# Second pass of a PEER block on 8 cores: the places of the expert_v rows follow a measured load of partition groups instead of a fixed rotation

## The edit

- The list's entries go to places in steps of four partitions instead of eight (`place_no`).
- GpSimd makes two tables: a 128 x 128 matrix with 256 where row and column lie in the same group of four, twice side by side (`members_twice`), and a row of levels (`level_row`).
- VectorE counts per partition the `expert_v` rows of the first pass and the alone picks of the second (`add_load`). TensorE sums these for the eight partitions that form a group (two groups of four that lie 64 apart), adds the level and, per slot, counts the alone picks up to each partition (`loads`). The places are put in order of load plus level (`rank_rows`, `load_row`, `number_places`, `place_row`), and for each slot VectorE writes a 128 x 128 matrix that takes the n-th alone pick to the n-th place of that order (`move_rows`).
- `place_all` and `turn_weights` use these matrices in place of the rotation. `note_alone` and one small multiplication in `weights` go.

```diff
@@ -49,6 +49,7 @@
 LISTS = 2
 LISTED = LISTS * P
 ROW_AT, ROW_STEP = PK + 32, PK + 32
+PLACE_AT, MEMBERS = 64, 4
 PE_DOTS = (4, 9)
 MASK_AT = [P * (TOP * k - k * (k - 1) // 2) for k in range(TOP + 1)]
 
@@ -226,6 +227,11 @@
             act_u = sb(late, "act_u", [P, QUADS, TOP])
             act_g = sb(late, "act_g", [P, QUADS, TOP])
             spread = sb(late, "spread", [P, QUADS, TOP, OWN])
+            members_twice = sb(late, "members_twice", [P, 2, P])
+            load = sb(late, "load", [P, 2, 2])
+            rank_col = sb(late, "rank_col", [P, 1])
+            place_of = sb(late, "place_of", [P, 1])
+            row_rank = sb(late, "row_rank", [P, TOP])
         PS = ctx.enter_context(nc.psum_tensor("PS", [P, 8, BLK], F32))
 
         ident = const[:, C_ID:C_ID + P]
@@ -285,9 +291,12 @@
         prod_left = ev[:, 1, 64:192].rearrange("p (c s t) -> p c s t", c=2, s=LISTS)
         prod_piece = ev[:, 1, 192:288].bitcast(B16).rearrange("p (s c t) -> p s c t", s=LISTS, c=PARTS)
         list_spread = ev[:, 1, 288:352].rearrange("p (s t) -> p s t", s=LISTS)
+        level_row = spread[:, 1, 0:P // OWN, :].rearrange("p k t -> p (k t)")
         list_mask = same[:, 0:LISTS * TOP * P].rearrange("p (s c) -> p s c", s=LISTS)
         u_turned = same[:, 2 * TOP * P:6 * TOP * P].bitcast(F32).rearrange("p (s c) -> p s c", s=LISTS)
         half_turned = [t[:].rearrange("p k c -> p (k c)").bitcast(F32) for t in (hot_a, hot_b)]
+        moved = [same[:, MASK_AT[TOP] - 2 * 8 * P:MASK_AT[TOP]].bitcast(F32).rearrange("p (k c) -> p k c", k=8),
+                 merged_t[:, 8 * P:].rearrange("p (k c) -> p k c", k=8)]
         own_token = same[:, 6 * TOP * P:6 * TOP * P + 2 * TOP * PARTS * OWN].bitcast(F32)
 
         raw_landed = [sem(f"raw_landed{i}") for i in range(RAW)]
@@ -472,8 +482,18 @@
 
             pool.wait_ge(hm_lo, 1)
             pool.wait_ge(x2_sq, 4)
-            pool.iota(place_no[:], [[P, LISTS], [1, P // LANES], [P // LANES, LANES]], base=0, channel_multiplier=0,
+            pool.iota(place_no[:], [[P, LISTS], [1, P // MEMBERS], [P // MEMBERS, MEMBERS]], base=0, channel_multiplier=0,
                       allow_small_or_imprecise_dtypes=True).then_inc(tables_set, 1)
+            pool.memset(load[:], 0.0).then_inc(upto_set, 1)
+            pool.memset(members_twice[:], 256.0).then_inc(upto_set, 1)
+            pool.wait_ge(upto_set, 4)
+            pool.affine_select(members_twice[:], members_twice[:], [[0, 2], [-MEMBERS, P // MEMBERS], [0, MEMBERS]], ALU.is_ge, 0.0,
+                               base=0, channel_multiplier=1).then_inc(upto_set, 1)
+            pool.wait_ge(upto_set, 5)
+            pool.affine_select(members_twice[:], members_twice[:], [[0, 2], [MEMBERS, P // MEMBERS], [0, MEMBERS]], ALU.is_ge, 0.0,
+                               base=MEMBERS - 1, channel_multiplier=-1).then_inc(upto_set, 1)
+            pool.iota(level_row, [[64 * 256 + 64, 2], [MEMBERS, P // 2 // MEMBERS], [16 * 256 + 1, MEMBERS]], base=0, channel_multiplier=0,
+                      allow_small_or_imprecise_dtypes=True).then_inc(upto_set, 1)
             pool.iota(iota_k, [[1, PK]], base=0, channel_multiplier=0, allow_small_or_imprecise_dtypes=True
                       ).then_inc(tables_set, 1)
             pool.iota(scan_row[:, PK:PK + 1], [[0, 1]], base=-PK, channel_multiplier=1, allow_small_or_imprecise_dtypes=True
@@ -1205,11 +1225,31 @@
                     mm = pe.matmul(PS[:, 2, n * P:(n + 1) * P], list_name[:, n:n + 1].to_broadcast([P, P]), ident, start=True, stop=True)
                 mm.then_inc(list_mm, 1)
 
+            def loads():
+
+                pe.wait_ge(load_set, 1)
+                pe.wait_ge(upto_set, 7)
+                for i in range(2):
+                    for by in (0, P // 2 // LANES):
+                        pe.matmul(PS[:, 3, 0:2], rotated(members_twice, by), load[:, i, :], start=(i == 0 and by == 0), stop=False)
+                pe.matmul(PS[:, 3, 0:2], level_row, ident[:, 0:2], start=False, stop=True)
+                pe.matmul(PS[:, 3, PLACE_AT:PLACE_AT + TOP], upto[:, 0, :], alone, start=True, stop=True).then_inc(load_mm, 1)
+
+            def load_row():
+
+                pe.wait_ge(load_set, 2)
+                pe.matmul(PS[:, 3, 2 * P:3 * P], rank_col[:].to_broadcast([P, P]), ident, start=True, stop=True).then_inc(load_mm, 1)
+
+            def place_row():
+
+                pe.wait_ge(load_set, 3)
+                pe.matmul(PS[:, 3, P:2 * P], place_of[:].to_broadcast([P, P]), ident, start=True, stop=True).then_inc(load_mm, 1)
+
             def place_all():
 
-                pe.wait_ge(flagged, 5)
+                pe.wait_ge(moved_set, TOP)
                 for k in range(TOP):
-                    mm = pe.matmul(PS[:, 1, 2 * k:2 * k + 2], rotated(ident_twice, k), choice[:, 1, k, :], start=True, stop=True)
+                    mm = pe.matmul(PS[:, 1, 2 * k:2 * k + 2], moved[k // 8][:, k % 8, :], choice[:, 1, k, :], start=True, stop=True)
                 mm.then_inc(placed_all, 1)
 
             def turn_own(i):
@@ -1282,7 +1323,7 @@
                 pe.wait_ge(weights_set, g // 2 + 1)
                 pe.wait_ge(act_set, g // 2 + 1)
                 for k in range(4 * g, 4 * g + 4):
-                    mm = pe.matmul(PS[:, 4 + g, (k % 4) * OWN:(k % 4 + 1) * OWN], rotated(ident_twice, k), w_diag[:, k, :],
+                    mm = pe.matmul(PS[:, 4 + g, (k % 4) * OWN:(k % 4 + 1) * OWN], moved[k // 8][:, k % 8, :], w_diag[:, k, :],
                                    start=True, stop=True)
                 mm.then_inc(w_turned, 1)
 
@@ -1334,6 +1375,9 @@
             list_out()
             values(0, 2)
             values(0, 3)
+            loads()
+            load_row()
+            place_row()
             place_all()
             list_products()
             name_columns(1)
@@ -1750,8 +1794,7 @@
                                               act_g[:, a, half], ALU.mult, ALU.mult))
                 left = gate[:, a, 1, half]
                 if a:
-                    step(dve.tensor_tensor(looked[:, half], left, alone[:, half], ALU.mult))
-                    dve.tensor_tensor(w_diag[:, half], looked[:, half].unsqueeze(2).to_broadcast([P, 8, OWN]),
+                    dve.tensor_tensor(w_diag[:, half], left.unsqueeze(2).to_broadcast([P, 8, OWN]),
                                       diag.unsqueeze(1).to_broadcast([P, 8, OWN]), ALU.mult).then_inc(weights_set, 1)
                 for c in range(PARTS):
                     step(dve.tensor_copy(piece[:, half, c], left))
@@ -1834,6 +1877,7 @@
 
                 at = slice(4 * g, 4 * g + 4)
                 if g == 0:
+                    dve.tensor_scalar(choice[:, 1], name[:, 1, :].unsqueeze(2).to_broadcast([P, TOP, 2]), -float(EXPERTS), None, ALU.add)
                     dve.wait_ge(list_mm, 5)
                     step(dve.tensor_copy(list_rows, PS[:, 2, 0:LISTED]))
                 for k in range(4 * g, 4 * g + 4):
@@ -1843,12 +1887,32 @@
                 dve.scalar_tensor_tensor(eidx[:, 1, at], listed_slot[:, at], float(EXPERTS), name[:, 1, at], ALU.mult, ALU.add
                                          ).then_inc(flagged, 1)
 
-            def note_alone():
-
-                dve.tensor_scalar(choice[:, 1, :, 1], listed_slot, -1.0, 1.0, ALU.mult, ALU.add)
-                dve.tensor_scalar(alone, listed_slot, -1.0, 1.0, ALU.mult, ALU.add)
-                dve.scalar_tensor_tensor(choice[:, 1, :, 0], listed_slot, float(EXPERTS), name[:, 1, :], ALU.mult, ALU.add
-                                         ).then_inc(flagged, 1)
+            def add_load():
+
+                dve.wait_ge(upto_set, 3)
+                dve.tensor_reduce(load[:, 0, 0:1], last[:, 0, :], AX.X, ALU.add)
+                step(dve.tensor_scalar(alone, listed_slot, -1.0, 1.0, ALU.mult, ALU.add))
+                dve.tensor_reduce(load[:, 1, 0:1], alone, AX.X, ALU.add).then_inc(load_set, 1)
+
+            def rank_rows():
+
+                dve.wait_ge(load_mm, 1)
+                dve.tensor_tensor(row_rank[:], PS[:, 3, PLACE_AT:PLACE_AT + TOP], alone, ALU.mult)
+                dve.tensor_copy(rank_col[:], PS[:, 3, 0:1]).then_inc(load_set, 1)
+
+            def number_places():
+
+                dve.wait_ge(load_mm, 2)
+                dve.tensor_scalar(often, PS[:, 3, 2 * P:3 * P], rank_col[:], None, ALU.is_le, ALU.add, accum_out=place_of[:]
+                                  ).then_inc(load_set, 1)
+
+            def move_rows():
+
+                dve.wait_ge(load_mm, 3)
+                dve.wait_ge(merge_turned, 4)
+                for k in range(TOP):
+                    dve.tensor_scalar(moved[k // 8][:, k % 8, :], PS[:, 3, P:2 * P], row_rank[:, k:k + 1], None, ALU.is_equal
+                                      ).then_inc(moved_set, 1)
 
             def mask_lists():
 
@@ -1861,7 +1925,8 @@
             def keep_all():
 
                 dve.wait_ge(placed_all, 1)
```

(9 more changed lines are left out.)

## The computation

```python
def peer(x, w_q, sub_keys, expert_u, expert_v):
    ...
    e_idx = (jnp.take_along_axis(i1, pos // P_TOPK, axis=-1) * P_KEYS
             + jnp.take_along_axis(i2, pos % P_TOPK, axis=-1))
    g = jax.nn.softmax(best, axis=-1)
    ...
        u = expert_u[eb]
        act = jax.nn.gelu(jnp.einsum('thkd,td->thk', u, xb).astype(jnp.float32), approximate=False)
        return jnp.einsum('thk,thkd->td', (gb * act).astype(xb.dtype), expert_v[eb])
    ...
x = x + peer(rms_norm(x, norm2_w), w_peer_q, sub_keys, expert_u, expert_v)
```

## Baseline

| | before |
|---|---|
| median of 3 runs | 715.5 us (713.17 to 721.95) |
| profiled execution, its own time | 713.88 us |
| its span on the slowest core (core 7) | 712.1 us |
| spans of all cores | 698.4 to 712.1 us |
| granted TensorE clock, mean of a core | 0.880 to 0.907 |
| HBM read, slowest core | 245.97 MB, 346 GB/s over the span |

### Profiler output for the unedited kernel

One profiled execution on the slowest core, in us unless ns is written; L12 is line 12 of the kernel. 1 busy time (PEld: TensorE's weight loads), 2 busy tenths in 40 slices (PEclk: granted clock), 3 DMA queues, 4 the chain that ended last, 5 costly groups with the idle time before them and its releaser, 6 DMA issues.

```text
span 712.1 us, 8796 instructions; the slowest of 8 cores (698.4 to 712.1 us)
## 1 busy us (share of the span) xinstructions
PE 598.7 (84%) x3012; PEld 410.7 (58%) x3012; DVE 591.1 (83%) x880; ACT 452.0 (63%) x629; POOL 121.3 (17%) x95
## 2 busy tenths in 40 slices
PE   2799899999888989999888998998759789892555
PEld 1667688778656756679764455443336774392320
DVE  3899798898998999889769888888789898689800
ACT  2777977686868888978778777787646841041000
POOL 1000000010010000000010000000074584488610
PEclk9999999999999999999879888999979658787697
DMA  8999999999999999999999999999999999899992
GB/s 256 338 312 341 344 338 343 328 340 344 340 341 327 322 345 343 344 331 338 339 336 348 328 338 341 341 344 331 335 336 344 342 315 334 291 331 338 340 319 110
DMA packets 34220, 233.10 MB, mean 327 GB/s; under 512 B 5650, under 2 KB 5666, under 8 KB 5866
## 3 DMA queue, kind: packets, MB, share of 16 engines
q1 hardware_dynamic: 24048, 174.34, 72.4%
q0 software_dynamic: 9968, 58.13, 24.3%
q10 hardware_dynamic: 160, 0.07, 0.1%
HBM read 245.97 MB, written 0.26 MB: 346 GB/s over the span
## 4 chain that ended last, share of the span: by engine, by line
PE 37%; DMA 25%; DVE 24%; issue 6%; ACT 6%; DVEq 0%; POOLq 0%; SPq 0%; POOL 0%; ACTq 0%
DMA raw<-in_units 14%; DVE wlo L1371 10%; PE PS L880 6%; DMA raw<-in_expert_u,eidx 5%; PE PS L881 5%; PE PS L890 4%; DMA gx<-in_expert_v,vidx 4%; PE PS L891 4%; ACT whi L536 3%; PE PS L935 3%; PE PS L1294 2%; PE PS L875 2%; DVE raw L1731 2%; PE PS L877 2%; PE PS L876 2%
## 5 line engine op out<-in xcount | busy, mean ns | idle before, releaser
L1371 DVE TENSOR_TENSOR wlo<-raw,whi 128x1024 fp32r<-128x1024 f32 x328 | 389.7, 1234 | 38.6 <-ACT whi L536 18.5
L536 ACT ACTIVATE whi<-raw 128x1024 fp32r<-128x1024 f32 x328 | 333.8, 1053 | 100.4 <-DMA raw<-in_units 30.5
L880 PE MATMUL PS<-whi,xt 128*128 128x512 f32 x288 | 122.2, 424 | 10.8 <-DVE wlo L1371 10.4
L881 PE MATMUL PS<-wlo,xt 128*128 128x512 f32 x288 | 115.9, 403 | 0.0
L880 PEld LDWEIGHTS PS<-whi,xt 128*128 128x128 f32 x288 | 55.6, 193 | 31.3 <-DVE wlo L1371 13.9
L881 PEld LDWEIGHTS PS<-wlo,xt 128*128 128x128 f32 x288 | 55.7, 193 | 9.3
L890 PE MATMUL PS<-whi,heads_t 128*64 128x512 f32 x128 | 58.7, 458 | 2.8 <-DVE wlo L1371 2.7
L891 PE MATMUL PS<-wlo,heads_t 128*64 128x512 f32 x128 | 54.9, 429 | 0.0
L935 PE MATMUL PS<-const,ev 64*128 64x32 f32 (+2 forms) x272 | 36.8, 279 | 14.6 <-ACT ev L631 10.6
L935 PEld LDWEIGHTS PS<-const,ev 128*128 128x128 f32 (+1 forms) x272 | 35.0, 196 | 24.1 <-ACT ev L631 14.1
L1731 DVE SCALAR_TENSOR_TENSOR raw<-raw,xw 128x2048 f32<-128x2048 f32 x16 | 36.3, 2286 | 6.5 <-DMA raw<-in_expert_u,eidx 6.4
(11 more groups left out here) (386 smaller groups left out, 932.8 us busy)
## 6 DMA issues: line engine op xcount, KB each, us to landing
raw<-in_units SPq DMA_DIRECT2D x164, 1024.0 KB, 12.5
xs<-in_x_seq SPq DMA_DIRECT2D x2, 1024.0 KB, 9.2
raw<-in_expert_u,eidx POOLq DMA_INDIRECT x17, 21.3
x<-in_x_own POOLq DMA_DIRECT2D x1, 256.0 KB, 8.1
out<-ev SPq DMA_DIRECT2D x1, 256.0 KB, 2.1
raw<-in_expert_v,vidx POOLq DMA_INDIRECT x14, 14.7
gx<-in_expert_u,eidx POOLq DMA_INDIRECT x9, 16.5
gx<-in_expert_v,vidx POOLq DMA_INDIRECT x9, 24.1
```

The costliest lines, as they stand in the source:

```text
L536: act.activation(whi[:, u % HI, :], raw[:, n % RAW, (u % 2) * HW:(u % 2 + 1) * HW], ACT.Copy).then_inc(hi_made, 1)
L880: pe.matmul(PS[:, b % 2, :], x, vh, start=first, stop=False)
L881: mm = pe.matmul(PS[:, b % 2, :], x, vl, start=False, stop=last)
L1371: dve.tensor_tensor(wlo[:, u % LO, :], raw[:, n % RAW, (u % 2) * HW:(u % 2 + 1) * HW], whi[:, u % HI, :].bitcast(F32), ALU.subtract).then_ ...
```

## Forecast, written ahead of the run

The prediction took the kernel to be bound by the gathers, with an uneven tail worth up to 6.7 us. Expecting most of that and no added work reaching the end, it summed 715.5 - 5 = 710.5 us, range 705.5 to 716.

## Timing with the edit

The kernel now needs 0.91% more time.

The changed kernel takes 722.8 us (median of 23 runs, 717.0 to 742.8) against 714.9 us for the kernel before on the same chips (23 runs, 710.3 to 732.4). The ratio is 1.0091, with a 95% interval of 1.0068 to 1.0115: about 0.9% slower.

What follows compares the result with a forecast made beforehand.

Steps and rivals of the forecast that it cites:

- the new order takes most of the tail: End of the gathers, from 694 us: sharing the remaining load evenly gains up to 6.7 us, most of it expected.
- strongest way to the other side: Late list products and dots hold buffers, DMA engines run dry, groups aren't the engines': 720 us; no chance of its own.
- place_all moves back by 6 us and list_products with it. The queue of gathers then has over 20 us of work in it, so this should not reach the end.: After the first pass: both start later, place_all by 6 us, but over 20 us of queued gathers keeps this from the end.
- the small products: After the first pass's values at 620.8 us: nine products with three trips to VectorE add about 3 us.
- The price for the 16 matrices: VectorE's 16 writes of 128 x 128 before the dots: estimated 0.22 us each, 3.5 us together.
- the dots: VectorE's dots, first at 624.79 us before the change: expected to start near 627, about 2 us late.
- the prediction's sum: Whole kernel: 715.5 - 5 = 710.5 us.
- The other cores have tails of their own: Cores other than the slowest: 0.4 us and more below it, with tails the prediction could not see.

## Looking back

### Why the prediction was wrong

The prediction was 710.5 us, 5 us below the kernel before, with a range up to 716. The change measured 722.8 us, 0.9% above the kernel before.

**Main cause.** The change evens the load over groups of eight partitions that no DMA engine serves. An engine serves two groups of four partitions that lie 32 apart in the same half; the change sums and orders groups that lie 64 apart. With nothing changed but the groups, the time fell from 722.3 to 716.9 us on one chip (before: 715.4), and from 727.8 to 720.4 us on another, in a pair of kernels that both turn the list's rows early. On the first of these chips that is 5.4 of the 6.9 us that the change cost. The share of busy DMA engines shows it directly: with the change it stands at 0.49 to 0.52 from 690 to 705 us on core 7, at 208 to 218 GB/s, and with the right groups it is 1.01, 0.93 and 0.32.

**The step that failed: that the new order takes most of the tail.** The prediction read the tail rightly (on core 7, 0.64 of the engines busy for 6 us and 0.08 for 6 us more, which would be worth up to 6.7 us if shared evenly), and then took for granted that the order would share it. It did name what happened, groups that aren't those of the engines together with gathers that run dry, as its strongest way to the other side, at 720 us, and left it outside its range. Nothing in its rows spoke for the one or the other, although the trace could have told: with the kernel before, the sequences of fetched and skipped rows fit groups 32 apart in all of 576 packets on core 2, and groups 64 apart miss in 66. The Trainium skill, "DMA: Bandwidth & Descriptors", section "The descriptor swizzle", states the groups too: engine 0 writes partitions 0 to 3 and 32 to 35. The trace agrees, with 0 misses of 576 on that core.

**Why wrong groups are worse than no evening at all.** The rotation spread the picks by chance, 72 to 95 rows on an engine (core 5, second pass, outside the list). The new order fills its places from the front, and by its levels it puts partitions 0 to 63 first, which are eight whole engines: those got 126 to 128 rows and the others 15 to 79. The price was less than the rows suggest. On core 7 the fullest engine had 35.6 rows more than the mean over all gathers, and 2.6 with the right groups: 33 rows of 306 ns are an estimated 10 us, and the core lost 5.6 us (714.6 against 709.0, medians). Engines that work while others are idle go faster: eight of them moved 208 to 218 GB/s, some 27 GB/s each (213 / 8), where sixteen moved 335 to 343 GB/s, 21 GB/s each.

**The second step that failed: "place_all moves back by 6 us and list_products with it. The queue of gathers then has over 20 us of work in it, so this should not reach the end."** On core 7 the small products (eight, not the nine of the prediction) and their trips took 3.3 us (618.1 to 621.4), where 3 were expected. The price for the 16 matrices was nearly right (4.1 us for an estimated 3.5), and on core 7, which the prediction had looked at, the dots began only 0.75 us later (625.54 after 624.79) and `place_all` 4.9 us later (625.68 after 620.82). What it had wrong is the queue. The next gather needs a buffer that TensorE frees only when it has turned the list's rows, which now stands behind `place_all`. So the queue stood still on every core, 11.2 us on core 7 and 18.5 us on core 3. The work already in it lasted some 13 us, not 20: on core 3 the last gather before the stop was issued by 631.0 us, and the DMA engines were 0.27 busy from 644 to 645 us. On cores 4 to 7 the wait was shorter than that (8.0 to 11.4 us) and no stretch below one half came of it. On cores 0 to 3, where VectorE's wait for the first new products was 7.1 to 11.5 us long, the gathers stood still for 13.8 to 18.5 us and the engines ran dry, 0.31 busy from 640 to 650 us on core 3. The prediction counted the work left, and should have asked which buffer the next gather needs and which product frees it.

**What this second part costs.** Four cores pay it. With the right groups and this late chain, cores 0 to 3 end 5.2 us later on average than in the kernel before, and cores 4 to 7 not at all. In the time of the slowest core little of it shows there, as three of the four cores had room: 716.9 against 715.4 us, 1.0020 of the kernel before, with an interval of 0.9999 to 1.0041. On another chip the slowest cores themselves lie on the die with the late chain. There the kernel with the right groups took 725.9 and 726.7 us in the two executions without a low clock on cores 0 to 3, and 720.4 us when the list's rows were turned early. With the late chain and rows placed by the old rotation it was 1.3 us above the kernel before (723.1 and 721.7, not resolved).

**Why the gain isn't there even with the right groups.** On core 7 the prediction's sum holds: it ends 4.2 us earlier (713.2 to 709.0, medians), where 5 was predicted. But the time is that of the slowest core, and core 0 was only 0.3 us behind. With the right groups it ends at 714.8 instead of 712.9: its tail is even, and its DMA engines are 0.26 busy from 645 to 650 us, where they were 1.00 busy before. Cores 1 to 3 lost 5.6 to 6.7 us. "The other cores have tails of their own" was said in the prediction, but their own losses were not counted.

**The rival explanation: the late chain as the main cause.** It was tested by turning the list's rows ahead of `place_all`, with the wrong groups kept. Core 5's engines, which in two kernels with the late chain were 0.25 and 0.33 busy from 645 to 650 us, were then 0.99 busy, and the kernel still took 727.8 us, 1.0122 [1.0067, 1.0177] of the kernel before. The half share at the end had stayed. So the late chain is not needed for the loss; it adds to it, as said above. With the dry stretch and the wrong groups both mended the kernel took 720.4 us against 721.7 before; whether that is a gain of 0.2% or none, five runs do not tell.

**What stays open.** Why the first exchange between TensorE and VectorE behind `loads` takes so much longer on the cores of one die (see the last section). This feeds the late chain on these cores. Nothing was run to part it from the rest. The changed kernel with the early turning was not set beside the changed kernel on one chip, so what the early turning gains while the groups are wrong is not known.

### What to carry to other kernels

A scheme that balances the load of the DMA engines rests on which partitions an engine serves: read that from the packets of a trace first (fetched and skipped rows make a pattern that only one grouping fits). A share of busy DMA engines that falls and then stands at one half, instead of running out, says that half of the engines were given the work. When work is put ahead of a product, follow the buffers that the product frees, on every core and not on the slowest alone, and count the gain on the slowest core only up to the next one, here 0.3 us away.

### What the runs showed of the hardware that was not expected

- A skipped row of a gather costs its engine 6 ns from start to start, a fetched one of 8 KB 306 ns where nothing holds it up. With all sixteen engines at work packets took 0.38 us on average (core 7 before, 660 to 680 us; the median is still 0.31 us). Both kinds stay on the engine of their partition.
- Half of the engines are not half of the rate: 208 to 218 GB/s with eight, 335 to 343 GB/s with sixteen.
- A short exchange between TensorE and VectorE takes longer on one die. On core 3 the last product of `loads` is on record from 624.23 for 0.27 us, and VectorE, which waits for it alone, goes on at 631.79, with "remote" as the releaser. On core 5 the two lie less than 0.1 us apart:

```profile
618.24 0.37 PE L1236 MATMUL PS<-lists_sb,upto 128*128 128x16 f32 x2
618.65 0.17 DVE L1900 TENSOR_TENSOR row_rank<-PS,lists_sb 128x16 f32<-128x16 f32 x1 [1.60 <-PE PS L1236]
```

  The gap was 6.7, 1.2, 6.8 and 7.3 us on cores 0 to 3 and less than 0.1 us on cores 4 to 7. On some cores of the late die part of the time lies before it, in TensorE's own records: on core 3 the small products come 0.5 to 0.6 us apart with nothing on record that they wait for. VectorE's whole wait was 7.1 to 11.5 us on cores 0 to 3 and 1.6 to 2.7 us on cores 4 to 7. On another chip cores 4 to 7 had the long one, 6.2 to 10.7 us in four kernels. Some records of that die are missing too, so the profile can't say where the time passes.
- `place_all`'s matmuls took 0.22 us each (3.57 us for the first 16 of 32) where the granted clock was 0.50, the 1.2 GHz level: from 638.4 to 645.4 us on core 3, and the same 3.57 us on core 7 at a clock of 0.50 from 625.6 to 632.7 us, after TensorE had waited 4.32 us for the matrices. Before the change they took 0.15 us each (4.84 us for 32) on core 7, straight behind other products, where the granted clock was 0.75 on average from 620.8 to 625.7 us. Moved to another place in the order, the same products cost 2.2 us more.
